# Products of constants on TensorE around the statistics matmul of nine norms

**Profiler page.** How to read it: one execution, slowest core, us unless ns; L and a number is a source line. 1 busy time by engine, 2 the same in 40 slices (tenths; PEclk the granted TensorE clock), 3 DMA queues, 4 the chain that set the end, 5 groups by cost and what they waited for, 6 DMA issues and landing times.

```text
span 3288.0 us, 46067 instructions
## 1 busy us (share of the span) xinstructions
PE 3030.6 (92%) x18820; PEld 2642.9 (80%) x18820; DVE 1890.7 (58%) x2444; ACT 1282.9 (39%) x1614; POOL 577.9 (18%) x448
## 2 busy tenths in 40 slices
PE   5989989989899998999889889889899988999899
PEld 3868867856688886888776789879899988989899
DVE  5343344489543335333468755697566668765665
ACT  5232134478421223122246433434544443444433
POOL 1100110000110002101010010298000008920000
PEclk9999999999899999999999999999999998999999
DMA  7354221366333333242324356635265653534564
GB/s 222 108 176 114 83 91 64 100 208 206 89 95 104 99 87 90 75 115 82 99 84 136 115 156 181 163 110 161 88 189 142 190 161 105 167 116 135 169 178 135
DMA packets 645098, 426.25 MB, mean 130 GB/s; under 512 B 15792, under 2 KB 643632, under 8 KB 644784
## 3 DMA queue, kind: packets, MB, share of 16 engines
q1 hardware_dynamic: 644912, 423.61, 43.7%
HBM read 422.52 MB, written 1.05 MB: 129 GB/s over the span
## 4 chain that ended last, share of the span: by engine, by line
PE 73%; DVE 10%; POOL 6%; ACT 5%; issue 3%; DMA 2%; SPq 0%; DVEq 0%; POOLq 0%; ACTq 0%
PE ps L667 20%; PE ps L669 20%; PE ps L668 20%; POOL cb_product L2071 3%; DVE w_lo L1426 3%; ACT w_hi L1023 2%; DVE h_hi L1531 2%; POOL cb_sum L2077 1%; PE pm L882 1%; PE ps L710 1%; PE ps L862 1%; DVE cb_sum L1898 1%; DVE scaled L1495 1%; PE ps L707 1%; PE ps L784 1%
## 5 line engine op out<-in xcount | busy, mean ns | idle before, releaser
L667 PE MATMUL ps<-h_hi,w_hi 128*128 128x256 f32 (+1 forms) x3584 | 1177.6, 329 | 103.1 <-POOL h_lo L2036 38.9
L1426 DVE TENSOR_TENSOR w_lo<-raw,w_hi 128x2048 fp32r<-128x2048 f32 (+2 forms) x448 | 995.2, 2224 | 355.7 <-ACT w_hi L1023 353.8
L668 PE MATMUL ps<-h_lo,w_hi 128*128 128x256 f32 (+1 forms) x3584 | 1166.8, 326 | 0.0
L669 PE MATMUL ps<-h_hi,w_lo 128*128 128x256 f32 (+1 forms) x3584 | 1165.7, 325 | 0.0
L1023 ACT CAST w_hi<-raw 128x2048 fp32r<-128x2048 f32 (+2 forms) x448 | 768.5, 1715 | 500.7 <-PE ps L669 466.4
L667 PEld LDWEIGHTS ps<-h_hi,w_hi 128*128 128x128 f32 x3584 | 700.6, 195 | 174.1 <-issue 64.4
L668 PEld LDWEIGHTS ps<-h_lo,w_hi 128*128 128x128 f32 x3584 | 701.2, 196 | 49.9 <-issue 0.4
L669 PEld LDWEIGHTS ps<-h_hi,w_lo 128*128 128x128 f32 x3584 | 700.2, 195 | 50.5
L2036 POOL TENSOR_TENSOR act_lo<-sil,act_hi 128x512 f32 (+3 forms) x132 | 144.3, 1093 | 1538.4 <-DVE act_hi L1571 983.1
L667 PE MATMUL ps<-act_hi,w_hi 128*128 128x512 f32 (+1 forms) x1056 | 356.0, 337 | 4.6 <-POOL act_lo L2036 4.6
L669 PE MATMUL ps<-act_hi,w_lo 128*128 128x512 f32 (+1 forms) x1056 | 355.5, 337 | 0.0
(11 more groups left out here) (286 smaller groups left out, 3331.9 us busy)
## 6 DMA issues: line engine op xcount, KB each, us to landing
raw<-in_ada_w SPq DMA_DIRECT2D x72, 1024.0 KB, 5.1
raw<-in_w_in SPq DMA_DIRECT2D x62, 1024.0 KB, 5.3
raw<-in_ffn_pre_wi SPq DMA_DIRECT2D x88, 512.0 KB, 5.0
raw<-in_ffn_post_wi SPq DMA_DIRECT2D x88, 512.0 KB, 5.0
raw<-in_ffn_pre_wo SPq DMA_DIRECT2D x32, 704.0 KB, 4.6
raw<-in_ffn_post_wo SPq DMA_DIRECT2D x32, 704.0 KB, 4.7
raw<-in_w_ffn_gate SPq DMA_DIRECT2D x44, 512.0 KB, 4.0
raw<-in_w_ffn_up SPq DMA_DIRECT2D x44, 512.0 KB, 5.2
```

Of the source, the lines that this page charges most:

```text
L667: pe.matmul(o, hi, x_hi[:, k, 0:N], start=k == 0, stop=False)
L668: pe.matmul(o, hi, x_lo[:, k, 0:N], start=False, stop=False)
L669: last = pe.matmul(o, weights(w_lo[u.slot], u, k, m * P, P), x_hi[:, k, 0:N], start=False, stop=k == run.kc - 1)
L1426: nc.vector.tensor_tensor(w_lo[u.slot][:, 0:n], raw[u.slot][:, 0:n], w_hi[u.slot][:, 0:n].bitcast(F32), ALU.subtract).then_inc(lo_ready, 1)
```

**Starting point.**

| what | value |
|---|---|
| time, median of 3 runs | 3288.71 us (3281.11 to 3291.52) |
| span of the profiled execution | 3288.0 us |
| TensorE busy | 3030.6 us (92%) |
| VectorE busy | 1890.7 us (58%) |
| ScalarE busy | 1282.9 us (39%) |
| TensorE's part of the chain that ended last | 73% |
| TensorE waits at the statistics matmul for the sum of squares | 64.1 us in 10 waits, the longest 25.9 |
| of the same wait at the nine norms behind a projection | 3.6 to 5.2 us each |
| granted clock, 3082.90 to 3084.20 us (the statistics matmul of the last norm) | 0.50 |
| granted clock, 1869.40 to 1870.60 us (that of the first norm with N = 256) | 0.99 |

**Reference program.**

```python
def rms(x):
    xf = x.astype(jnp.float32)
    return (xf * lax.rsqrt(jnp.mean(xf * xf, axis=-1, keepdims=True) + EPS)).astype(x.dtype)

def modulate(h, shift, scale):
    return h * (1 + scale) + shift

def ffn_step(t, sh, sc, g, wi, wo):                      # first block
    return t + 0.5 * g * swiglu(modulate(rms(t), sh, sc), wi, wo)
...
h = rms_norm(x, g_mix[l])                                # second block, twice
proj = h @ w_in[l]
...
x = x + merged @ w_merge[l]
h2 = rms_norm(x, g_ffn[l])
gt = causal_dwconv(h2 @ w_ffn_gate[l], ffn_conv_w[l])
x = x + (jax.nn.silu(gt) * (h2 @ w_ffn_up[l])) @ w_ffn_down[l]
```

**Patch.** A function `spin` issues float32 matmuls of the constant matrix of ones with 512 columns of the constants, into the second bank of the PSUM tile `pm`, whose contents nobody reads. At each of the nine norms behind a projection TensorE issues four of them before it waits for the sum of squares, and behind the statistics matmul five more with N = 512 or three with N = 256. Nothing else is changed.

```diff
+            def spin(n):
+
+                for _ in range(n):
+                    pe.matmul(pm[:, 1, :], con("ones"), con_sb[:, 0:512], start=True, stop=True)
+
             def statistics(s):
                 N, b = s.N, s.b
                 pe.wait_ge(con_landed, 32)
                 if b["mods_summed"]:
                     pe.wait_ge(S["mods_summed"], b["mods_summed"])
+                if s.after is not None:
+                    spin(4)
                 pe.wait_ge(S["square_added"], b["square_added"] + KC)
                 pe.matmul(pm[:, 0, 0:N], con("ones"), square_sum[:, 0:N], start=True, stop=True).then_inc(S["square_summed"], 1)
+                if s.after is not None:
+                    spin(5 if N == BOTH else 3)
```

**Estimate beforehand.** TensorE was taken to set the pace around the norms. The statistics matmuls' 6 us and 10 us from matmuls behind second-block norms made 16 us, nearly all reaching the end: 3272.5 us, between 3265 and 3281.

**After the run.** The edit hardly moved the run time (-0.33%).

The changed kernel takes 3275.08 us (median of 7 runs, 3273.93 to 3284.16) against 3288.71 us (7 runs, 3281.11 to 3292.92): the ratio is 0.9967, 95% interval 0.9953 to 0.9982. A second comparison on another occasion gave 0.9973 (0.9961 to 0.9985). By the ratios the change is worth about 0.3%, some 9 to 11 us of 3288; the medians themselves differ by 13.6 us on the first occasion and by 7.7 us on the second. The span of the profiled execution went from 3288.0 to 3272.8 us.

The account below looks back on a forecast made before the run.

Parts of the forecast that it names:

- the spins fit into the pauses: At the norms: four spins 3.4 us, three 2.6, five 4.3, delaying nothing or by a tenth of a microsecond.
- The way to a loss that was named: Spins overrun the pauses at half clock, each of nine norms 2 to 3 us later, 3310 us; slower had chance 0.03.
- the statistics matmul gives back 1.0 us at four norms with N = 512 and 0.5 us at four with N = 256: At the norms' statistics matmul: full instead of half clock returns these times, together 6 us.
- the first unit behind a norm of the second block gives back 2.5 us: Behind second-block norms: 24 matmuls take 2.7 us instead of 5.20, 2.5 us at each of four norms, 10 us.
- nearly all of it reaches the end: Stages behind the norms are paced by TensorE or start from its products, so nearly all 16 us reach the end.
- the stage behind the other two norms of the second block passes the gain on: Behind the norms ahead of `w_in`: the stage is paced by TensorE or starts from its products, so gains reach the end.
- behind the norms of the first block nothing more returns: Behind first-block norms: chunks come more slowly and TensorE waits even at half clock, so nothing beyond the statistics matmul's gain.

Follow-up runs that it names:

- run 48: Not a run label: in "run 48 times" it is a verb, counting how often the named VectorE instructions ran over the six traces.

**Why the prediction was right, and where it missed.**

The main cause is the clock of TensorE, kept at 2.4 GHz through the pauses of the norms. At the last norm the statistics matmul took 0.70 us at clock 1.00 where it had taken 1.19 us at 0.50, and in the 5.2 us behind the next pause 38 matmuls were issued at clock 1.00 where 24 had been at 0.51. Over the whole span the mean granted clock rose from 0.964 to 0.978.

Forecast were 3272.5 us, 16 us gained. The ratios of two comparisons, 0.9967 and 0.9973, are 11 and 9 us. The range and the mechanism held, and the gain was forecast too high. That the first median, 3275.08 us, lies only 2.6 us from the forecast is in part luck: in that pair of traces the last matmul starts 15.2 us earlier, and 3.8 us of these lie ahead of the first spin, where nothing was changed. The second median was 3279.29 us. A gain of over 0.3% had been given a chance of 0.80: the first ratio (0.33%) is just above that line and the second (0.27%) just below.

- That the spins fit into the pauses: right. Four took 3.60 us ahead of the statistics matmul (3.4 forecast) and delayed it by nothing that the trace shows; three took 2.74 us (2.6 forecast) with 0.71 us of the pause left over, five took 4.46 us (4.3 forecast) with 1.4 to 1.8 us left over. The way to a loss that was named, four spins at half clock ahead of the statistics, did not come about, as they start right behind dense matmuls and ran at clock 1.00. With the spins behind the statistics alone, three of them ran at half clock at one norm, took 5.15 us and made the next dense matmul 0.85 us late.
- That the statistics matmul gives back 1.0 us at four norms with N = 512 and 0.5 us at four with N = 256: right within a tenth, 2.04 to 1.12 us and 1.19 to 0.70 us. From the start of the last dense matmul ahead of the statistics to that of the 50th behind it, the four norms with N = 512 became 0.8 to 1.0 us shorter (0.6 at the fourth in a second trace). With the spins ahead of the statistics alone the kernel gained 4.3 us by the ratio (0.9987, 0.9976 to 0.9999).
- That the first unit behind a norm of the second block gives back 2.5 us, "as VectorE makes chunks fast enough": too high, and the reason failed. Its first 48 matmuls took 8.1 to 8.3 us and then 6.45 us, 1.6 to 1.9 us less. Once TensorE is at full clock, VectorE sets the pace: a chunk comes in about 0.86 us (two instructions of 0.48 and 0.42 us), while six matmuls 0.12 us apart need 0.72. With the statistics, 2.2 to 2.5 us were gained at each of these norms, not 3.0.
- That nearly all of it reaches the end, because the stages behind are paced by TensorE: this step failed at two of the four. In the gated feed-forward step a chain mostly of ScalarE and VectorE (weight splits, three taps, gate, product) sets when the last chunk of activations is ready, and the first unit of the down projection waits for it. TensorE came 2.2 to 2.4 us earlier and waited 2.73 us instead of 1.39, counted from matmul start to matmul start; behind the longer wait the clock dropped, and the next 36 matmuls took 5.91 us instead of 4.42. All in all the time from such a norm to the next became 0.3 to 0.6 us longer, where 3.0 us of gain were forecast: of the 16 us, 6 went there. With two spins put into just that wait the matmuls behind it ran at full clock again, and that time was 1.4 to 1.7 us shorter than with the change alone.
- That the stage behind the other two norms of the second block passes the gain on: borne out. From the norm ahead of `w_in` to the next norm the kernel took 397.7 us in the first of the two layers and 397.5 in the second, and in three traces with both kinds of spins 393.7, 397.2, 393.6 and 392.9, 394.1, 395.0 us: a mean gain of 3.2 us against 3.0 forecast. That agreement hides two things, as only 2.2 to 2.5 us were gained at the norm, and the first layer differs by 3.5 us between two traces of the same kernel. The second layer shows the passing on most cleanly. With the spins ahead of the statistics alone 0.2 us were gained at its norm and 0.1 us by the next one, with those behind alone 1.1 and 1.3 us, and with two more spins in the gated step 2.2 and 2.5 us. What the traces differ by beyond that, up to 2.4 us, was not explained. GpSimd's convolution made 43% of the chain of waits from 2086 to 2400 us in the kernel before (29.6% and 13.5%, its product and its sum), in the first layer, and was not among the chain's largest parts there in the changed kernel; but it was not in the second layer of the kernel before either, and that took as long as the first.
- That behind the norms of the first block nothing more returns, as TensorE waits for chunks even at half clock: right. From the first dense matmul behind the norm to the 49th it took 14.68 us before and after at the first three of them, and 13.83 and then 14.01 us at the fourth.

Added up: about 3.8 us from the four norms with N = 512, about 6.4 us from the two stages behind `w_in`, about 0.9 us lost in the two gated feed-forward steps, 9.3 us, against 11 and 9 us by the ratios. Taking for the stages behind `w_in` only what was gained at their norms, 4.7 us, the sum is 7.6 us, an estimate that both intervals still hold (5.9 to 15.5 us and 4.9 to 12.8 us).

On the clock's levels the Trainium skill, "TensorE: Matmul & The Clock Gate", Part 1, names two states, 1.2 and 2.4 GHz, and says that back-to-back matmuls start N columns divided by 1.2 GHz apart at the lower one. The trace agrees: 24 matmuls of 256 columns in 5.20 us at clock 0.51 are 0.217 us each, against an estimate of 0.213 worked out from that page.

**What to carry to other kernels.**

A pause of TensorE can be paid twice: as waiting, and as half speed behind it. In this kernel products without a use won back the second part where they filled the pause from its start and where what stood behind the pause was paced by TensorE. Begun after the clock had fallen, three of them took 5.15 us instead of 2.74 and overran the pause. So look one stage further: work that arrives earlier at a point that another engine sets only waits there longer, and the longer wait can drop the clock anew; here that turned a gain of 2.2 to 2.4 us into a loss of 0.3 to 0.6 us. Filled with two spins as well, that wait cost only its own length, and 1.0 to 1.2 us of the gain reached the next norm.

**What the runs showed of the hardware.**

The length of the pause alone did not say whether the clock would hold: after 3.79 us of waiting the statistics matmul ran at full clock (0.67 us), after 3.60 us at another norm at half (1.19 us), in the same trace of the kernel before. With spins only behind the statistics, it ran at a mean clock of 0.85 and 0.99 at the first two norms (1.21 and 1.10 us) and at 0.50 at the next two (2.04 us each), though the second pause was 4.4 us and the other three 4.7 us, from matmul start to matmul start. In the gated feed-forward step of the changed kernel a wait of only 2.45 us was followed by half clock (0.58 on average over the 3.8 us behind it).

A two-input VectorE instruction took over twice as long while GpSimd worked. The timeline of before, where GpSimd was busy until 2295.1 us, and that of after, where it had ended at 2279.3:

```profile
2289.85 1.82 DVE L1866 TENSOR_TENSOR sel_gt<-sel_gt,sel_eq 128x256 f32<-128x256 f32 x2
```

```profile
2282.50 0.76 DVE L1875 TENSOR_TENSOR sel_gt<-sel_gt,sel_eq 128x256 f32<-128x256 f32 x2
```

The same two instructions on the same shapes took 1.82 and 0.76 us. Over the six traces these and the two that follow them a little later (`sel_mask<-sel_gt,con_sb`) run 48 times: the 42 with no GpSimd instruction beside them took 0.41 to 0.42 us each, the six with one 0.61 to 0.96 us. This is one way in which the stretches behind `w_in` can differ; that it accounts for all of their scatter was not shown. The Trainium skill, "Advanced Engine Details and Errata", section "Mode Summary" under "VectorE Performance Modes", says that VectorE's second SBUF port is shared with GpSimd, which fits these rows.
